# Activation sums spread over single tiles, modulation off the pairs, weight-block sums on VectorE

**Trace summary.** The page is one execution under the profiler, slowest core; times in us unless marked ns, Lnnn a source line. Parts: engine busy times, 40 slices in busy tenths (PEclk is TensorE's granted clock), DMA queues, the critical chain, the costliest instruction groups (busy, mean ns, idle before and its releaser), DMA issues.

```text
span 3239.9 us, 58122 instructions
## 1 busy us (share of the span) xinstructions
PE 2834.0 (87%) x24343; PEld 2689.0 (83%) x24343; DVE 2243.7 (69%) x3246; ACT 1115.2 (34%) x1760; POOL 1020.9 (32%) x706
## 2 busy tenths in 40 slices
PE   6799898979688879998998899999987779899997
PEld 4799898969577768998998789999986748899997
DVE  4988989446456545898888888888346375766865
ACT  3322323323433223322333423324334354423423
POOL 3322423000365203452543524624001000434633
PEclk8899999989799979999999999999988889999999
DMA  5234343301000012233233133232200201122221
GB/s 213 98 131 137 114 146 116 107 33 52 1 10 4 4 46 72 91 120 129 93 122 124 62 134 113 87 134 85 95 20 14 87 2 40 52 79 83 75 85 66
DMA packets 77311, 265.35 MB, mean 82 GB/s; under 512 B 8800, under 2 KB 8928, under 8 KB 76672
## 3 DMA queue, kind: packets, MB, share of 16 engines
q1 hardware_dynamic: 75456, 251.84, 22.7%
q0 software_dynamic: 1600, 9.87, 0.9%
HBM read 257.87 MB, written 3.81 MB: 81 GB/s over the span
## 4 chain that ended last, share of the span: by engine, by line
PE 51%; DVE 27%; issue 8%; ACT 6%; POOL 6%; DMA 2%; DVEq 0%; SPq 0%; ACTq 0%; POOLq 0%
PE ps L2174 14%; PE ps L2175 14%; PE ps L2232 11%; DVE ops L466 5%; DVE late_mem L2631 5%; DVE ops L419 2%; DVE x L2886 1%; POOL ring L3016 1%; DVE g_lo L2747 1%; POOL w_mem L3012 1%; POOL w_mem L3013 1%; DMA ring<-w_ada 1%; POOL sv L2995 1%; PE ps L1119 1%; PE ps L1986 1%
## 5 line engine op out<-in xcount | busy, mean ns | idle before, releaser
L2232 PE MATMUL ps<-h_hi,ops 128*128 128x320 f32 (+1 forms) x2560 | 611.3, 316 | 30.9 <-DVE ops L466 29.2
L2232 PE MATMUL ps<-t_hi,ops 128*128 128x320 f32 (+1 forms) x1920 | 479.7, 325 | 95.0 <-DVE ops L466 94.9
L419 DVE TENSOR_TENSOR ops<-ring,ops 128x1024 fp32r<-128x1024 f32 (+2 forms) x211 | 228.7, 1085 | 420.6 <-ACT ops L414 419.5
L2232 PEld LDWEIGHTS ps<-h_hi,ops 128*128 128x128 f32 x2560 | 449.8, 194 | 32.4 <-DVE ops L466 30.5
L2174 PE MATMUL ps<-g_hi,ops 128*128 128x320 f32 x1408 | 431.6, 314 | 33.8 <-DVE g_lo L2747 19.1
L2232 PEld LDWEIGHTS ps<-t_hi,ops 128*128 128x128 f32 x1920 | 348.8, 200 | 107.7 <-DVE ops L466 107.5
L2175 PE MATMUL ps<-g_hi,ops 128*128 128x320 f32 x1408 | 426.1, 310 | 0.0
L2232 PE MATMUL ps<-h_lo,ops 128*128 128x320 f32 (+1 forms) x1280 | 403.5, 315 | 0.0
L414 ACT ACTIVATE ops<-ring 128x1024 fp32r<-128x1024 f32 (+2 forms) x211 | 188.7, 895 | 576.6 <-PE ps L2175 405.2
L2174 PE MATMUL ps<-h_hi,ops 128*128 128x322 f32 (+1 forms) x1072 | 334.1, 319 | 37.6 <-DVE ops L419 26.1
L2631 DVE SCALAR_TENSOR_TENSOR late_mem<-late_mem,scond 128x1024 f32<-128x1024 f32 x224 | 323.7, 1486 | 31.8 <-DVE x L2886 18.0
(11 more groups left out here) (405 smaller groups left out, 5937.6 us busy)
## 6 DMA issues: line engine op xcount, KB each, us to landing
late_mem<-w_ada SPq DMA_DIRECT2D x128, 512.0 KB, 3.3
ring<-w_up0a SPq DMA_DIRECT2D x44, 512.0 KB, 4.4
ring<-w_up0b SPq DMA_DIRECT2D x44, 512.0 KB, 4.3
ring<-w_up1a SPq DMA_DIRECT2D x44, 512.0 KB, 3.4
ring<-w_up1b SPq DMA_DIRECT2D x44, 512.0 KB, 3.8
ring<-w_mlstm SPq DMA_DIRECT2D x18, 512.0 KB, 3.2
ring<-w_ada SPq DMA_DIRECT2D x16, 512.0 KB, 5.6
ring<-w_out SPq DMA_DIRECT2D x16, 512.0 KB, 3.3
```

Of the source, the lines that this page charges most:

```text
L419: dve.tensor_tensor(w_lo(n, cols), ring[:, r, 0:cols], w_hi(n, cols).bitcast(F32), ALU.subtract).then_inc(split_ready, 1)
L2232: mm = pe.matmul(to, weights[:, at], acts[part][:, k0 + k, cols], start=k == 0 and weights is hi and part == 0, stop=k == KEYS - 1 and wei ...
```

**Starting point.**

- time, median of 3: 3261.29 us (3247.34 to 3262.61)
- profiled execution: 3241.71 us, span 3239.9 us
- TensorE (PE) matmul busy: 2834.0 us, 87% of the span, 24343 instructions
- VectorE (DVE) busy: 2243.7 us, 69%
- ScalarE (ACT) busy: 1115.2 us, 34%
- GpSimd (POOL) busy: 1020.9 us, 32%
- mean granted TensorE clock: 0.939 of full speed

**Reference program.**

```python
def modulation(cond, ada_w, ada_b):
    m = jax.nn.silu(cond) @ ada_w + ada_b
    return jnp.split(m[:, None, :], N_MOD, axis=-1)

def swiglu(h, w1, w2):
    gate, up = jnp.split(h @ w1, 2, axis=-1)
    return (jax.nn.silu(gate) * up) @ w2
...
        sh1, sc1, gt1, sh2, sc2, gt2, sh3, sc3, gt3 = modulation(cond, ada_w[l], ada_b[l])
        h = rms_norm(x, norm_g[l, 0]) * (1 + sc1) + sh1
        x = x + 0.5 * gt1 * swiglu(h, ffn_w1[l, 0], ffn_w2[l, 0])
...
        x = x + gt2 * mix
        h = rms_norm(x, norm_g[l, 2]) * (1 + sc3) + sh3
        x = x + 0.5 * gt3 * swiglu(h, ffn_w1[l, 1], ffn_w2[l, 1])
```

**Patch.**

- The tiles of part a are all single, in the first stage those of part b as well. Pairs per stage go from 20 to 16, in the first stage to 11: from 80 to 59 in all.
- Of the activation sums, t2 to t4 are formed at tiles 1, 3, 5 and 7 of part a; the remaining one (`turn1`, which overwrites h) in the first `down` tiles before the first pair.
- Modulation steps lie on single `up` tiles and `down` tiles; only in the first stage are there also some on the pairs of part c.
- The first two `down` tiles of each part run all their blocks but the last, then wait for the last gated block, then run it for both.
- The weight-block sums (`summed`) are formed on VectorE.

```diff
-ALONE = 4
...
-TURN_STEPS = {0: (0,), 1: (1, 2), 2: (3,)}
+TURN_STEPS = {1: 0, 3: 1, 5: 2, 7: 3}
...
+    def single(layer, name):
+
+        return name[3] == "a" or (layer, name) == (0, "up0b")
...
-                for u in range(ALONE if name[3] == "a" else 0, blocks, 2):
+                for u in range(blocks if single(layer, name) else 0, blocks, 2):
...
-        def ahead_low(dve, m):
+        def ahead_low(dve, m, summed):
 
             if m >= tiles or held & {m - 1, m}:
                 return
             if m in pair_first:
                 low_group(dve, m, 0)
+                summed(pair_first[m], m)
...
+        def turns_after(layer, j, part):
+
+            at = PARTS.index(part)
+            return single(layer, f"up{j}{part}") and not single(layer, f"up{j}{PARTS[at + 1]}")
...
-                alone = up and part == "a" and t < ALONE
-                want = 1
                 if run == (0, 0):
-                    want = 2 if up and part != "a" and t == 4 else 1
-                elif run == (0, 1):
-                    want = int(not up or part == "b" or part == "c" and t < 6)
+                    want = int(not up or single(layer, name) or part == "c" and t < 10)
+                elif up:
+                    want = int(single(layer, name) and t not in TURN_STEPS)
                 else:
-                    want = int(not up or part == "a" and not alone)
+                    want = int(part != "a" or t not in (2, 5))
...
+                def two_with_late_block():
+
+                    for u in range(2):
+                        begin(0, u)
+                        for k in range(k_blocks - 1):
+                            block(u, k)
+                    pe.wait_ge(gated_ready, last_k)
+                    for u in range(2):
+                        mm = block(u, k_blocks - 1)
+                        summed = md_sums.get((layer, name, u))
+                        if summed is not None:
+                            mm = sums_over_rows(*summed, md_out((b0 + u) % SETS))
+                        mm.then_inc(tiles_done, 1)
...
-                elif name[:4] == "down":
+                elif last_k is not None:
+                    two_with_late_block()
+                    for t in range(2, n):
+                        one(t // 4, t % 4)
+                elif name[:2] == "up":
...
-                    fresh = not at and name[3] == "a"
+                    fresh = not at
...
-                            q = seven(layer, f"up{j // 2}{part}", run)
-                            pe.wait_ge(joined, 7 * q + 1)
+                                linear(layer, up, 2 * f, DB, h_hi, h_lo, ready=ready, root=root)
+                            elif single(layer, up):
+                                linear(layer, up, 2 * f, DB, h_hi, h_lo)
+                            else:
+                                q = seven(layer, up, run)
                             gated += f
                             pe.wait_ge(gated_ready, gated + 1)
+                            if q is not None:
+                                pe.wait_ge(joined, 7 * q + 1)
                             linear(layer, f"down{j // 2}{part}", DB, f, g_hi, g_lo, gated + 2, behind=q)
...
+                        if run is not None and t < KEYS:
+                            high_turn1(run, t)
...
+            def summed(q, n):
+
+                half = KEYS * P
+                r0, r1 = ring[:, n % RING, :], ring[:, (n + 1) % RING, :]
+                for m in (n, n + 1):
+                    dve.wait_ge(land[m % RING], 16 * (m // RING + 1))
+                if q:
+                    dve.wait_ge(product, 6 * q - 2)
+                turn(dve.tensor_tensor(w_sum[:, half:], r1[:, 0:half], r1[:, half:], ALU.add))
+                dve.tensor_tensor(w_sum[:, 0:half], w_sum[:, half:], r0[:, 0:half], ALU.subtract).then_inc(w_summed, 1)
+                dve.wait_ge(w_summed, 3 * q + 1)
+                dve.wait_ge(op_split, 3 * q + 1)
+                dve.tensor_tensor(r0[:, half:], r0[:, half:], w_sum[:, 0:half], ALU.subtract).then_inc(w_summed, 1)
+                dve.tensor_tensor(r1[:, 0:half], r0[:, 0:half], r1[:, 0:half], ALU.subtract).then_inc(w_summed, 1)
...
-                dve.wait_ge(t_full, KEYS * run + k + 1)
-                low, high = fold[:, k % 2, 0, :], fold[:, k % 2, 1, :]
+                dve.wait_ge(t_full, 2 * KEYS * run + k + 1)
+                low, high = fold[:, 0, :], fold[:, 1, :]
                 t3 = t_sum[:, k, T3:T3 + HN]
                 t2 = t_sum[:, k, T2 + EDGE:T2 + EDGE + HN]
                 t4 = t_sum[:, k, T4 + EDGE:T4 + EDGE + HN]
-                done = 16 * run + 4 * k
+                done = 16 * run + 3 * k
                 dve.tensor_tensor(t3, high[:, RIGHT], low[:, RIGHT], ALU.subtract).then_inc(t_formed, 1)
-                dve.tensor_tensor(turn1[:, k, :], low[:, RIGHT], low[:, LEFT], ALU.subtract).then_inc(t_formed, 1)
                 dve.wait_ge(t_formed, done + 1)
                 dve.tensor_tensor(t2, t3, low[:, LEFT], ALU.add).then_inc(t_formed, 1)
-                dve.wait_ge(t_formed, done + 3)
+                dve.wait_ge(t_formed, done + 2)
                 dve.tensor_tensor(t4, high[:, LEFT], t2, ALU.subtract).then_inc(t_formed, 1)
...
+            def turn1_of(run, k):
+
+                dve.wait_ge(t_full, 2 * KEYS * run + KEYS + k + 1)
+                whole = (sv, pv)[k % 2][:, EDGE:EDGE + NT]
+                dve.tensor_tensor(turn1[:, k, :], whole[:, RIGHT], whole[:, LEFT], ALU.subtract).then_inc(t_formed, 1)
+                dve.wait_ge(t_high, 8 * run + KEYS + k + 1)
+                dve.tensor_tensor(h_lo[:, k, H_RIGHT], turn1[:, k, :], h_hi[:, k, H_RIGHT].bitcast(F32), ALU.subtract)\
                    .then_inc(t_ready, 1)
...
-                for t in range(ALONE if name[3] == "a" else 0):
+                for t in range(count if single(layer, name) else 0):
                     f = t // 2
                     dve.wait_ge(tiles_done, SPLITS + n0 + t + 1)
-                    if t + SPLITS < ALONE:
-                        low_part(dve, n0 + t + SPLITS)
-                    elif t + SPLITS == ALONE:
-                        low_group(dve, n0 + ALONE, 0)
-                    if t == ALONE - 1:
-                        dve.wait_ge(t_high, 5 * run + 5)
-                        dve.tensor_tensor(h_lo[:, 0:KEYS, H_RIGHT], turn1, h_hi[:, 0:KEYS, H_RIGHT].bitcast(F32),
-                                          ALU.subtract).then_inc(t_ready, 1)
+                    ahead_low(dve, n0 + t + SPLITS, summed)
...
-                    for k in TURN_STEPS.get(t, ()):
-                        form_turns(run, layer, 2 * int(name[2]), k)
-                    for k in TURN_STEPS.get(t, ()):
-                        low_turns(run, k)
-                    if t + SPLITS == ALONE:
-                        low_group(dve, n0 + ALONE, 1)
+                    if name[3] == "a" and t in TURN_STEPS:
+                        form_turns(run, layer, 2 * int(name[2]), TURN_STEPS[t])
+                        low_turns(run, TURN_STEPS[t])
                     stream(layer, name, 0, t)
...
+                    if not last:
+                        summed(q + 1, n + 2)
                     dve.wait_ge(product, 6 * q + 6)
                     dve.tensor_tensor(pv[:, whole], p4[:, whole], so_far[:, whole], ALU.add).then_inc(joined, 1)
...
+                        if run is not None and t < KEYS:
+                            turn1_of(run, t)
...
+            def whole_block(to, b):
+
+                return pool.tensor_tensor(to, h_hi[:, b, EDGE:EDGE + NT].bitcast(F32),
+                                          h_lo[:, b, EDGE:EDGE + NT].bitcast(F32), ALU.add)
+
             def ffn(layer, j, run, idx):
 
                 pool.wait_ge(h_ready, DB * idx + DB)
+                pool.wait_ge(root_ready, idx + 1)
                 for k in range(KEYS):
-                    if k >= 2:
-                        pool.wait_ge(t_formed, 16 * run + 4 * (k - 2) + 4)
+                    if k:
+                        pool.wait_ge(t_formed, 16 * run + 3 * k)
                     for half in range(2):
-                        b = k + KEYS * half
-                        ins = pool.tensor_tensor(fold[:, k % 2, half, :], h_hi[:, b, EDGE:EDGE + NT].bitcast(F32),
-                                                 h_lo[:, b, EDGE:EDGE + NT].bitcast(F32), ALU.add)
+                        ins = whole_block(fold[:, half, :], k + KEYS * half)
                     ins.then_inc(t_full, 1)
                 for part in PARTS:
                     name = f"up{j}{part}"
                     pairs = runs[layer, name]
                     late = after_norm(layer, name)
-                    summed(pairs[0][0], pairs[0][1])
+                    if not pairs:
+                        if turns_after(layer, j, part):
+                            pool.wait_ge(gated_ready, 2 + sum(PART) * run + sum(PART[:PARTS.index(part) + 1]))
```

(61 more changed lines are left out.)

35 lines of the change are left out of this document (17 added, 18 removed).

**After the run.** Change in run time: -2.6%.

The changed kernel takes 3162.69 us, median of 4 runs (3162.06 to 3180.61), against 3254.32 us of the kernel before: ratio 0.9735, 95% interval 0.969 to 0.9779. The prediction was 3202 us, with a range of 3150 to 3270.

The account below looks back on a forecast made before the run. TensorE was taken as the limit in the feed-forward stages, set back by VectorE; 37 - 80 - 12 - 10 is about -65 us, less some new waits in the down tiles, giving 3202 us, range 3150 to 3270.

Parts of the forecast that it names:

- the rival cause: Claim tested in the experiments: the gain comes from forming the weight-block sums on VectorE; no chance given.
- What bounds the kernel: Feed-forward stages: TensorE is the limit, 0.148 us per matmul in the last; in the others VectorE sets it back.
- 37 us for 252 more matmuls: 21 pairs become single tiles, 12 more matmuls each at 0.148 us: 37 us of TensorE added, all on the path.
- 10 us on the clock: A steadier clock would perhaps save 10 us.
- 80 us less idle time before pair matmuls: Of 126 us that TensorE idles before pair matmuls, nearly all for VectorE's late low parts, about 80 us saved.
- The 45 us that the prediction kept: Idle time before pair matmuls expected to remain for 59 pairs, from 15 us for 20 pairs in the last stage.
- 12 us from the late last block: Down tiles: running the last block late saves some 12 of the 33.8 us TensorE idles before them.
- The sums on VectorE: Four 128x512 operations a pair add about 2.2 us to VectorE; GpSimd's slow 1723 ns operations leave the chain of waits.
- the forecast 1.1: Low part of the summed block: 2175 ns beside GpSimd's sums, 1093 elsewhere, so 1.1 us comes back.
- The way to the other side: VectorE, working in order, limits all 59 pairs: 1.5 us more each, 89 us, about 3285 us; chance of slower 0.16.

**Why the prediction held, and where its terms were off.**

**Main cause.** In the feed-forward stages TensorE had been waiting for VectorE, and the change took VectorE's work away from the places with no room for it. The four stages lost 76 us (2010.5 to 1934.4 us in the traces). Put back alone, 16 modulation steps on the pairs of stages 2 and 3 cost 42 us, and TensorE's idle time before pair matmuls rose from 34.5 to 67.0 us; activation sums crowded into the first four tiles of a stage cost 25 us (6.5 us in the last stage, where this edit moved nothing else), and the idle time before single up tiles rose from 40.1 to 55.4 us; weight-block sums on GpSimd cost 15 us. Moving the sums to VectorE, the rival cause, is the smallest gain of the three. The late last block of the first two down tiles of a part was a loss: undone alone, it gave a further 10 us.

With all four undone the stages took 1996.0 us, 14.6 us less than before the change (the whole kernel 3246.04 us, ratio to the kernel before 0.9984, but in an execution with the longer form of a mixer stretch that the change does not touch). The 42 us are more than the modulation was worth by itself: in stage 3 the kernel before had only four of those eight steps on pairs. In stage 2, where they were put back exactly, it was 24.0 of the 27.6 us that the stage had gained. For stage 1, 24 of the 76 us, the same cause is in the main argued, not shown: its modulation was never put back.

**What bounds the kernel: right.** In a stretch of the last stage TensorE was busy for 79.95 of 81 us with 542 matmuls after the change, 0.148 us each, the rate on which the prediction was built.

**37 us for 252 more matmuls: right as work, not seen in the time.** TensorE's busy time in the four stages is 1832.7 us before and 1833.6 after. The steadier clock gave the 37 us back. The prediction had put 10 us on the clock; by the busy times it was about 36 us, and by the clock records, with TensorE busy at half clock for 117.7 us before and 51.8 after, about 30. This is the term most mis-sized: a wait behind which the clock is at half costs twice, once as idle time and once more in slower matmuls. In the kernel before, at the first pair of the last stage, TensorE stood idle for 7.58 us, and the 10.2 us from 2794.6 us on were granted half clock; the timeline of TensorE in that trace (start, us, and in brackets the idle time before) and the stretch (busy us by engine, granted clock third from the end) show it:

```profile
2799.82 0.64 PE L2232 MATMUL ps<-h_hi,ops 128*128 128x322 f32 x1 [7.58 <-DVE ops L466]
```

```profile
2794.60:2804.80 10.20, 4.99 (x18) 4.99 (x19) 9.32 (x10) 3.78 (x5) 4.62 (x4) 0.50 0.00 0
```

The Trainium skill, "TensorE: Matmul & The Clock Gate", section "What's actually happening", says that the clock has two levels, 1.2 and 2.4 GHz, and that the higher one is granted to a busy engine; the trace agrees, 0.50 in these 10.2 us and 1.00 over the whole last stage of the changed kernel.

**80 us less idle time before pair matmuls: right, a little low.** It fell from 126 to 34.5 us, by 91 us. The 45 us that the prediction kept came from the 15 us of such idle time in the last stage before, and half of these were the one wait of 7.58 us at the first pair, behind the activation sums, which the change removed as well. In stage 2's part b, with 5 modulation steps on 5 pairs of the changed kernel, the up part took 80.8 us, without them 65.9.

**12 us from the late last block: wrong in sign.** The first two down tiles of a part now run all blocks but the last, wait once for the last gated block, and end together. The wait for the gated block was counted as saved, and what the late block delays was not looked at: two tiles that end together hand VectorE its work for the next tile late. Idle time before down matmuls rose from 33.8 to 46.9 us; with the tiles one after the other again, and nothing else undone, it was 38.0 us, and the stages were 10.5 us shorter.

**The sums on VectorE: right, at a higher price.** A pair's four sums were put at 2.2 us, by half of 1093 ns; they take four times 0.69, 2.75 us. The 1093 ns are a mean over two shapes. With the shapes kept apart, the kernel before has, in the last stage:

```profile
L466 DVE TENSOR_TENSOR ops<-ring,ops 128x1024 fp32r<-128x1024 f32 x40 | 49.7, 1242 | 10.2 <-ACT ops L455 10.2
...
L466 DVE TENSOR_TENSOR ops<-ring,ops 128x512 fp32r<-128x512 f32 x20 | 15.9, 796 | 0.0
```

So 2.5 us would have been the half, and the low part of the summed block could come back to about 1.24 us and not 1.09. It fell from 2175 to 1216 ns, so 1.0 us came back, near the forecast 1.1. With the sums on GpSimd put back alone the last stage's part c, 6 pairs, took 77.2 us as before, in place of 74.8.

**The way to the other side: it did not come about, but it was near.** The fear was that VectorE becomes the limit of every pair, at 1.5 us each. In part b of stage 2 VectorE is now busy for 63.39 of 65.90 us and TensorE still for 63.05: it just fits. With modulation back on the pairs it no longer does, and then each step costs 3.0 us, where it cost 1.5 us in the kernel before (75.6 us for that part with five steps, 68.2 us for the same part of stage 3 without). There the sums on VectorE even cost time: with modulation on the pairs that part took 80.8 us with the sums on VectorE and 78.3 us with them on GpSimd (and the other parts undone too); without modulation it took 65.9 and 67.9 us. In that part the move of the sums is worth something only after the move of the modulation.

**What made the total miss.** Idle time and clock together were put at -102 us, and came out at about -113 (-77 and -36); with +37 the stages were forecast at -65 and came out at -76. That these are so close is in part luck: the late block (12 us saved in the forecast, 10.5 us lost) and the clock (10 against 36 us) missed by over 20 us each, in opposite directions. The two medians differ by 92 us; the mixer stretch of 62 or 81 us, which the change does not touch and which differs between executions, can account for the rest. The measured 3162.69 us lie 39 us under the forecast and 13 us above the lower end of the range.

Left open: why pairs on which no modulation was placed still take 0.157 to 0.162 us per matmul in stages 2 and 3, and 0.148 in stage 4. The trace shows one candidate: the modulation of the last two `down` tiles before them, four operations of 1.28 us, runs on VectorE after the pairs have begun (from 1386.0 us, in a part that begins at 1383.7). No run takes them away.

**What to carry to other kernels.**

Before work is moved between engines, see whether it can be moved between places: look for the stretches in which the side engine has room (here two single tiles of 14 us together, against a pair of 12.4 us that needs nearly all of VectorE) and put the deferrable work there, even if the main engine does more matmuls for it. Count a stall twice where the clock falls behind it. And when tiles are reordered to hide a wait, see which engine's work hangs on the end of each tile: finishing two tiles together starves the engine that prepares the third.

**What the runs showed of the hardware.**

- A VectorE operation can take about twice as long beside one of GpSimd. With the activation sums at the first four tiles, the timeline of GpSimd in the last stage has this row behind the sums (start, us; two operations):

```profile
2761.57 4.01 POOL L3021 TENSOR_TENSOR normed<-h_hi,h_lo 128x640 f32<-128x640 f32 x2 [6.21 <-DVE rest L2765]
```

  It ends at 2765.58. VectorE's low part of a 128x1024 weight tile starts at 2764.09 and takes 2.58 us: 1.49 us up to that end, and then 1.09, near what it takes alone, 1.22 us in the same stage:

```profile
2781.34 1.22 DVE L421 TENSOR_TENSOR ops<-ring,ops 128x1024 fp32r<-128x1024 f32 x1
```

  The Trainium skill, "SBUF — State Buffer", section "SBUF: two separate sides", says that the two engines share a pair of ports under an exclusive lock when a VectorE operation has two inputs in SBUF, and that the loser waits for the whole instruction; the trace agrees. The summed block's low part behaved alike, 2175 ns with the sums on GpSimd and 1216 ns with them on VectorE.
- Half of a 128x1024 operation is not its 128x512 price: in the last stage of the changed kernel a low part takes 1215 ns at 128x1024 and 790 ns at 128x512, half of 1215 being 608; a 128x512 weight-block sum takes 683 to 692 ns.
